# Long convolutions on sums and differences of mirrored tokens, with their units placed among projections

**Profile.** The page is one execution under the profiler, slowest core; times in us unless marked ns, Lnnn a source line. Parts: engine busy times, 40 slices in busy tenths (PEclk is TensorE's granted clock), DMA queues, the critical chain, the costliest instruction groups (busy, mean ns, idle before and its releaser), DMA issues.

```text
span 1591.5 us, 23435 instructions
## 1 busy us (share of the span) xinstructions
PE 1552.1 (98%) x9108; PEld 1335.1 (84%) x9108; DVE 1065.8 (67%) x1989; ACT 828.4 (52%) x1510; POOL 145.3 (9%) x142
## 2 busy tenths in 40 slices
PE   8999999999999999999999999999999999999998
PEld 7988999879878889878888888787888878888887
DVE  7688777786778768775593757516547855555674
ACT  6875555555666555453313456533336364545564
POOL 0110111110000304110000000000003010000010
PEclk9999999999999999999999999999999999999999
DMA  7576665565356545542102111224332324343333
GB/s 266 165 245 212 226 225 199 177 220 173 111 177 224 183 144 192 179 145 94 66 1 92 53 54 54 66 67 146 106 106 93 120 96 139 96 129 117 112 126 126
DMA packets 64207, 219.82 MB, mean 138 GB/s; under 512 B 8152, under 2 KB 10456, under 8 KB 63968
## 3 DMA queue, kind: packets, MB, share of 16 engines
q1 hardware_dynamic: 63104, 216.65, 40.9%
q10 hardware_dynamic: 992, 1.67, 0.4%
HBM read 217.19 MB, written 1.06 MB: 137 GB/s over the span
## 4 chain that ended last, share of the span: by engine, by line
PE 81%; DVE 10%; ACT 6%; issue 1%; DMA 1%; DVEq 0%; SPq 0%; ACTq 0%
PE PS L360 23%; PE PS L362 22%; PE PS L361 22%; PE PS L2907 3%; DVE WL L327 2%; ACT WH L310 2%; PE PS L2197 2%; PE PS L518 1%; PE PS L2264 1%; PE PS L2241 1%; PE PS L2016 1%; DVE X L491 1%; DVE TMP L483 1%; PE PS L2937 1%; PE PS L2251 1%
## 5 line engine op out<-in xcount | busy, mean ns | idle before, releaser
L327 DVE TENSOR_TENSOR WL<-RAWB,WH 128x1024 fp32r<-128x1024 f32 x345 | 425.4, 1236 | 221.6 <-ACT WH L310 216.0
L360 PE MATMUL PS<-RH,WH 128*128 128x256 f32 (+1 forms) x1560 | 496.9, 319 | 8.5 <-DVE RH L542 3.0
L361 PE MATMUL PS<-RH,WH 128*128 128x256 f32 (+1 forms) x1560 | 489.4, 314 | 0.0
L362 PE MATMUL PS<-RH,WL 128*128 128x256 f32 (+1 forms) x1560 | 489.4, 314 | 0.0
L310 ACT CAST WH<-RAWB 128x1024 fp32r<-128x1024 f32 x346 | 359.2, 1042 | 206.3 <-PE PS L362 195.5
L360 PEld LDWEIGHTS PS<-RH,WH 128*128 128x128 f32 x1560 | 297.7, 191 | 33.5 <-issue 5.5
L361 PEld LDWEIGHTS PS<-RH,WH 128*128 128x128 f32 x1560 | 297.8, 191 | 18.3 <-issue 0.2
L362 PEld LDWEIGHTS PS<-RH,WL 128*128 128x128 f32 x1560 | 297.5, 191 | 17.9
L360 PE MATMUL PS<-WH,RH 128*128 128x512 f32 (+1 forms) x768 | 304.5, 396 | 6.6 <-DVE WL L327 4.6
L361 PE MATMUL PS<-WL,RH 128*128 128x512 f32 (+1 forms) x768 | 296.6, 386 | 0.0
L362 PE MATMUL PS<-WH,RH 128*128 128x512 f32 (+1 forms) x768 | 296.3, 386 | 0.0
(11 more groups left out here) (370 smaller groups left out, 1621.4 us busy)
## 6 DMA issues: line engine op xcount, KB each, us to landing
RAWB<-ws SPq DMA_DIRECT2D x370, 512.0 KB, 3.5
AR<-ws SPq DMA_DIRECT2D x20, 512.0 KB, 5.0
X<-ws SPq DMA_DIRECT2D x4, 512.0 KB, 5.4
TMP<-gains SPq DMA_DIRECT2D x8, 256.0 KB, 4.2
AR<-stabilizers SPq DMA_DIRECT2D x16, 128.0 KB, 3.9
CS<-cs SPq DMA_DIRECT2D x1, 1472.0 KB, 7.9
X<-x SPq DMA_DIRECT2D x2, 512.0 KB, 4.0
AR<-dec ACTq DMA_DIRECT2D x2, 512.0 KB, 6.7
```

The costliest lines, as they stand in the source:

```text
L327: eng.e.tensor_tensor(k.WL[:, i % SPL, :], k.RAWB[:, i % RAW, :], k.WH[:, i % SPL, :].bitcast(F32), ALU.subtract).then_inc(*eng.done("wl", i))
L360: pe.e.matmul(o, wh, xh, start=first, stop=False)
L361: pe.e.matmul(o, wh, xl, start=False, stop=False)
L362: return pe.e.matmul(o, wl, xh, start=False, stop=last)
```

**Old kernel.**

- median of 3 runs: 1591.06 us (1590.79 to 1592.56)
- profiled execution, its time: 1593.22 us
- its span: 1591.5 us
- TensorE busy: 1552.1 us (98%)
- VectorE busy: 1065.8 us (67%)
- ScalarE busy: 828.4 us (52%)
- GpSimd busy: 145.3 us (9%)
- granted TensorE clock: 0.996
- VectorE product of 128x512, one operand in PSUM, in the convolution: 684 ns
- GpSimd sum of 128x512 (L3296): 1342 ns

**Computes.**

```python
def hyena_filter(n, w1, b1, freq, w2, b2, w3):
    f32 = jnp.float32
    t = jnp.linspace(0.0, 1.0, n, dtype=f32)[:, None]
    bands = jnp.linspace(1e-4, HY_BANDS - 1, HY_BANDS, dtype=f32)
    ang = (2.0 * math.pi / n) * jnp.arange(n, dtype=f32)[:, None] * bands
    z = jnp.concatenate([t, jnp.cos(ang), -jnp.sin(ang)], axis=-1)
    fr = freq.astype(f32)
    hdn = jnp.sin(fr * (z @ w1.astype(f32) + b1.astype(f32)))
    hdn = jnp.sin(fr * (hdn @ w2.astype(f32) + b2.astype(f32)))
    h = (hdn @ w3.astype(f32)).reshape(n, 2, HY_WIDTH)
    max_decay = math.log(HY_TARGET) / HY_SHORT_DECAY_PCT
    min_decay = math.log(HY_TARGET) / HY_LONG_DECAY_PCT
    deltas = jnp.linspace(min_decay, max_decay, HY_WIDTH, dtype=f32)
    h = h * jnp.exp(-t * jnp.abs(deltas))[:, None, :]
    two_sided = jnp.concatenate([h[:, 0], jnp.zeros((1, HY_WIDTH), f32), h[:0:-1, 1]], axis=0)
    return two_sided / jnp.sum(jnp.abs(two_sided), axis=0, keepdims=True)

def bidir_long_conv(u, filt):
    n = u.shape[1]
    uf = jnp.fft.rfft(u.astype(jnp.float32), n=2 * n, axis=1)
    ff = jnp.fft.rfft(filt, axis=0)
    return jnp.fft.irfft(uf * ff[None], n=2 * n, axis=1)[:, :n].astype(u.dtype)

def hyena_mixer(xv, conv_w, conv_b, f_w1, f_b1, f_freq, f_w2, f_b2, f_w3, hy_bias):
    n = xv.shape[1]
    x0, x1, v = _split(dw_conv(xv, conv_w, conv_b), (HY_WIDTH, HY_WIDTH, HY_WIDTH))
    filt = hyena_filter(n, f_w1, f_b1, f_freq, f_w2, f_b2, f_w3)
    g = v * x1
    return x0 * (bidir_long_conv(g, filt) + g * hy_bias.astype(g.dtype))
...
def even_mixer(...):
    xv_l, gh_l, q_l, k_l, v_l, ga_l = project(h_lat)   # project: _split(h @ w_in, EVEN_SPLITS)
    xv_c, gh_c, q_c, k_c, v_c, ga_c = project(h_ctx)
    ...
    y_lat = combine(hyena(xv_l), att_l, gh_l, ga_l)
    if need_ctx:
        y_ctx = combine(hyena(xv_c), block_attention(q_c, k_c, v_c), gh_c, ga_c)
```

**Patch.** Each channel's tokens are folded: token t plus and minus token 255 - t. The tables shrink to 128 folded tokens, so a transform takes one block of rows where it took two, and the inverse gives an even and an odd half of 128 columns, from whose sum and difference the tokens are put together. GpSimd folds (VectorE for the last block), and it adds the products of the spectra that VectorE added before. The filter's own transform works on even and odd lags: one matmul per frequency block in place of two, on input that GpSimd has scaled by the norm ahead of it; the skip term `hy_bias` is added to the filter at lag 0. The units' steps (`t` turn, `f` forward, `i` inverse) are laid among the projections (`p` x1 and cv, `x` x0), and four of the eight x0 projections move there from the stage's end. In the norm's root, constant factors are folded into other operations, so that an operation of VectorE drops out; ScalarE now waits for the constants there. The stabilizer transfers are issued by ScalarE's queue in place of SyncE's.

```diff
-    dve.wait_ge(*k.ACT.at(s, kind, tb, "ss", 0))
-    dve.e.tensor_scalar(v, c0, 1.0 / 1024, EPS, ALU.mult, ALU.add).then_inc(*dve.done(s, kind, tb, "v"))
-    dve.wait_ge(*dve.last())
-    dve.e.tensor_scalar(w, v, -0.5, None, ALU.mult).then_inc(*dve.done())
+    if not squared_by_dve(s, kind, tb):
+        dve.wait_ge(*k.ACT.at(s, kind, tb, "ss", 0))
+        dve.e.tensor_scalar(v, c0, EPS, None, ALU.add).then_inc(*dve.done(s, kind, tb, "v"))
...
+    first, second, scale, first_in, second_in = mean_parts(k, s, kind, tb)
+    r = stat(k, s, kind, tb)[3]
+    act.wait_ge(k.s_cs, 16)
+    act.wait_ge(*first_in)
+    act.wait_ge(*second_in)
+    act.e.activation(r, second, ACT.Ln, bias=first, scale=scale).then_inc(*act.done())
     act.wait_ge(*act.last())
-    act.e.activation(r, r, ACT.Exp, scale=-0.5).then_inc(*act.done(s, kind, tb, "r0"))
+    act.e.activation(r, r, ACT.Exp, bias=k.c_half, scale=-0.5).then_inc(*act.done(s, kind, tb, "r0"))
...
+    first, second, scale, first_in, second_in = mean_parts(k, s, kind, tb)
+    r, w = stat(k, s, kind, tb)[3:5]
+    dve.wait_ge(*first_in)
+    dve.wait_ge(*second_in)
+    dve.e.scalar_tensor_tensor(w, second, scale, first, ALU.mult, ALU.add).then_inc(*dve.done())
     dve.wait_ge(*dve.last())
     dve.wait_ge(*k.ACT.at(s, kind, tb, "r0"))
-    dve.e.tensor_scalar(w, w, r, r, ALU.mult, ALU.mult).then_inc(*dve.done())
+    dve.e.scalar_tensor_tensor(w, w, r, r, ALU.mult, ALU.mult).then_inc(*dve.done())
     dve.wait_ge(*dve.last())
-    dve.e.scalar_tensor_tensor(r, w, 1.5, r, ALU.add, ALU.mult).then_inc(*dve.done(s, kind, tb, "r"))
+    dve.e.scalar_tensor_tensor(r, w, 1.5, r, ALU.subtract, ALU.mult).then_inc(*dve.done(s, kind, tb, "r"))
...
-    elif p > 3:
-        f = p - 4
-        src = L.HP if f < 2 else L.HM
+    for f in {5: (1, 2), 6: (0,), 7: (3,)}.get(p, ()):
         b = k.ps.take(pe, s, "hf", c, f)
-        pe.wait_ge(*k.DVE.at(s, "sides", c, 1))
+        pe.wait_ge(*k.POOL.at(s, "scaled", c))
         pe.wait_ge(k.s_cs2, 16)
-        for n in range(2):
-            mm = pe.e.matmul(b, k.C("dft")[:, 512 * n + 128 * f:512 * n + 128 * f + 128], src[:, n, :], start=n == 0,
-                             stop=n == 1)
-        mm.then_inc(*pe.done(s, "hf", c, f))
+        pe.e.matmul(b, k.C("filt")[:, 128 * f:128 * f + 128], (L.HP if f < 2 else L.HM)[:, f % 2, :], start=True,
+                    stop=True).then_inc(*pe.done(s, "hf", c, f))
...
+    if p == 5:
+        act.wait_ge(*k.POOL.at(s, "scaled", c))
+        for f in (1, 2):
+            act.wait_ge(*k.DVE.at(s, "hf", c - 1, f))
+            act.wait_ge(*k.PE.at(s, "hf", c, f))
+            act.e.activation(L.FT[f - 1], k.ps.of(s, "hf", c, f), ACT.Copy).then_inc(*act.done(s, "hf", c, f))
+            k.ps.free(act, s, "hf", c, f)
...
+    if p > 5:
+        f, g = ((0, 1), (3, 2))[p - 6]
+        b, cc = k.ps.of(s, "hf", c, f), slice(512 * c, 512 * c + 512)
         dve.wait_ge(*k.PE.at(s, "hf", c, f))
-        dve.wait_ge(*k.DVE.at(s, "norm", c))
-        v.tensor_tensor(L.HF[:, f, 512 * c:512 * c + 512], k.ps.of(s, "hf", c, f), L.NI,
-                        ALU.mult).then_inc(*dve.done(s, "hf", c, f))
+        dve.wait_ge(*k.ACT.at(s, "hf", c, g))
+        v.tensor_tensor(L.HF[:, p % 2 * 2, cc], b, L.FT[g - 1], ALU.add).then_inc(*dve.done())
+        v.tensor_tensor(L.HF[:, p % 2 * 2 + 1, cc], b, L.FT[g - 1], ALU.subtract).then_inc(*dve.done(s, "hf", c, g))
...
+    if p in (3, 4):
+        cc = slice(256 * (p - 3), 256 * (p - 3) + 256)
+        pool.wait_ge(*k.DVE.at(s, "norm", c, p - 3))
+        for x in (L.HP, L.HM):
+            for n in range(2):
+                pool.e.tensor_tensor(x[:, n, cc], x[:, n, cc], L.NI[:, cc], ALU.mult).then_inc(*pool.done())
+    if p == 4:
+        pool.wait_ge(k.s_skip, 16 * (c + 1))
+        pool.wait_ge(*pool.last())
+        pool.e.tensor_tensor(L.HP[0:1, 0, :], L.HP[0:1, 0, :], L.FT[0][0:1, :], ALU.add).then_inc(*pool.done(s, "scaled", c))
...
-SPEC_STEPS = [(u, p) for u, p in rounds([3] * 4) if (u, p) != (0, 0)]
+CONV_STEPS = [(x[0], int(x[1])) for x in
+              "p0 p1 p2 p3 p4 t0 p5 f0 t1 p6 f1 i0 p7 i1 x0 t2 x1 f2 t3 x2 f3 i2 x3 i3".split()]
...
+def fold(k, eng, j):
+
+    L, s = Even2(k), "even2"
+    x, g = halves(k.sq.of(s, "x1", j)), L.G[:, j, :].rearrange("p (q n t) -> p q n t", q=2, n=2)
+    eng.wait_ge(*k.DVE.at(s, "x1cv", j))
+    for n, op in enumerate((ALU.add, ALU.subtract)):
+        eng.e.tensor_tensor(g[:, :, n, :], x[:, :, 0:128], x[:, :, 255:127:-1], op).then_inc(*eng.done(s, "g", j))
+    k.sq.free(eng, s, "x1", j)
...
+    for kind, j in CONV_STEPS:
+        q, c = SPEC_UNITS[j % 4]
+        if kind == "p":
+            project(k, pe, (s, "x1", j), "e_w_in", 8 + j, rhs, 512, ready)
+            if j == 0:
+                mod_turn_pe(k, pe, SEAM_BANKS[s][0])
+            project(k, pe, (s, "cv", j), "e_w_in", 16 + j, rhs, 512, ready)
+            if j == 0:
...
+        elif kind == "x":
+            project(k, pe, (s, "x0", j), "e_w_in", j, rhs, 512, ready)
+        elif kind == "t":
+            turn_unit_pe(k, pe, L, j)
+        elif kind == "f":
             pe.wait_ge(*k.DVE.at(s, "table"))
-            pe.wait_ge(*k.DVE.at(s, "gt", u, 1))
-            gh, gl = L.turned(k, u)
+            pe.wait_ge(*k.DVE.at(s, "gt", j, 1))
+            gh, gl = L.turned(k, j)
             for fb in range(2):
                 for part in range(2):
+                    n = fb ^ part
                     b = k.ps.take(pe, s, "u", q, c, fb, part)
-                    for n in range(2):
-                        mm = three(pe, b, L.forwards(k, n, 2 * part + fb), (gh[:, n, :], gl[:, n, :]), n == 0, n == 1)
+                    mm = three(pe, b, L.forwards(part, fb), (gh[:, n, :], gl[:, n, :]), True, True)
                     mm.then_inc(*pe.done(s, "u", q, c, fb, part))
         else:
-            rows = [L.SPC.of(s, q, c, 0, 0), L.SPC.of(s, q, c, 1, 0), L.SPC.of(s, q, c, 0, 1), L.C1.of(s, q, c, 1, 1)]
-            pe.wait_ge(*k.DVE.at(s, "spec", q, c))
-            for jj in range(4):
-                b = k.ps.take(pe, s, "y", q, 4 * c + jj)
-                for f in range(4):
-                    mm = pe.e.matmul(b[:, 0:256], rows[f][:, 128 * jj:128 * jj + 128], L.idft(f), start=f == 0, stop=f == 3)
-                mm.then_inc(*pe.done(s, "y", q, 4 * c + jj))
+            row = [[L.SPC.of(s, q, c, 0, 0), L.SPC.of(s, q, c, 0, 1)], [L.SPC.of(s, q, c, 1, 0), L.C1.of(s, q, c, 1, 1)]]
+            pe.wait_ge(*k.POOL.at(s, "spec", q, c))
+            for odd in (1, 0):
+                b = k.ps.take(pe, s, "y", q, c, odd)
+                for jj in range(4):
+                    cc = slice(128 * jj, 128 * jj + 128)
+                    for fb in range(2):
+                        mm = pe.e.matmul(b[:, cc], row[fb][fb ^ odd][:, cc], L.back(k, fb, fb ^ odd), start=fb == 0,
+                                         stop=fb == 1)
+                mm.then_inc(*pe.done(s, "y", q, c, odd))
             for name in ((0, 0), (1, 0), (0, 1)):
                 L.SPC.free(pe, s, q, c, *name)
             L.C1.free(pe, s, q, c, 1, 1)
...
+                for part, (dst, m0, m1) in enumerate(((a, hr, hi), (x, hi, hr))):
+                    y = L.YT.take(dve, s, q, c, fb, part)
+                    dve.wait_ge(*k.PE.at(s, "u", q, c, fb, 0))
+                    v.tensor_tensor(dst, ur, m0, ALU.mult).then_inc(*dve.done())
+                    dve.wait_ge(*k.PE.at(s, "u", q, c, fb, 1))
+                    v.tensor_tensor(y, ui, m1, ALU.mult).then_inc(*dve.done(s, "product", q, c, fb, part))
+                for part in range(2):
+                    k.ps.free(dve, s, "u", q, c, fb, part)
+        else:
+            e, o = halves4(k.ps.of(s, "y", q, c, 0)), halves4(L.OT.of(s, q, c))
+            g = L.G[:, 4 * c:4 * c + 4, :]
+            a = 256 * q
+            dve.wait_ge(*k.ACT.at(s, "y", q, c))
+            dve.wait_ge(*k.PE.at(s, "y", q, c, 0))
+            v.tensor_tensor(g[:, :, a:a + 128], e, o, ALU.add).then_inc(*dve.done())
+            v.tensor_tensor(g[:, :, a + 255:a + 127:-1], e, o, ALU.subtract).then_inc(*dve.done(s, "conv", q, c))
+            k.ps.free(dve, s, "y", q, c, 0)
+            L.OT.free(dve, s, q, c)
+            dve.wait_ge(*dve.last())
...
+    for kind, j in CONV_STEPS:
+        q, c = SPEC_UNITS[j % 4]
+        if kind == "p" and folds(k, j) is k.POOL:
+            fold(k, pool, j)
+        elif kind == "f":
+            for fb in range(2):
+                a, x = L.SPC.of(s, q, c, fb, 0), (L.C1 if fb else L.SPC).of(s, q, c, fb, 1)
+                for part, (dst, op) in enumerate(((a, ALU.subtract), (x, ALU.add))):
+                    pool.wait_ge(*k.DVE.at(s, "product", q, c, fb, part))
+                    pool.e.tensor_tensor(dst, dst, L.YT.of(s, q, c, fb, part), op).then_inc(*pool.done(s, "spec", q, c))
+                    L.YT.free(pool, s, q, c, fb, part)
...
-        x = k.at2.of(s, "x0", j)
```

(195 more changed lines are left out.)

87 lines of the change are left out of this document (50 added, 37 removed).

**Forecast.** The prediction took TensorE, busy 98% of the span, to set the end. Gains of 11, 14 and 7 us, together 31.6, against 2 us of losses: 1591.1 - 31.6 + 2 = about 1561 us, range 1555 to 1568.

**Effect.** Faster: a run takes 1.8% less time than it did.

The changed kernel takes 1562.47 us (median of 4 runs, 1561.97 to 1565.24) against 1591.81 us of the kernel before on the same chip: 29.3 us less, ratio 0.9818, interval 0.9803 to 0.9834. The forecast was 1561 us. On another chip the two gave 1561.66 and 1591.47 us (ratio 0.9811, 0.9796 to 0.9825).

A forecast was written before the change was run, and what follows sets the result against it.

The forecast's parts named there:

- Forward transforms, 11 us: In the convolution units, folded tokens need 12 matmuls a unit, 48 fewer over four units at 0.23 us: 11 us gained.
- inverse ones, 14 us: In the four units, inverse matmuls of 128 columns instead of 256: 6.91 to about 3.5 us a unit, 14 us gained.
- The units are covered by projections in between, only the last are tight: Spectra ready 7 to 9 us after their transform; projections of 5.5 us or inverses of 3.5 us fill in between.
- The feared way to slower: GpSimd late: four inverses wait 8 us each, each filter half 10 us; about 1611 us; slower given 0.03.
- Filter transform, 7 us gained, against 1 to 2 us of waits in each half: Filter stage: one matmul a block gains 7 us; GpSimd's nine scaling operations may hold TensorE 1 to 2 us a half.
- Stabilizer transfers on ScalarE's queue and the lighter norm, under 1 us: Norm arithmetic mostly off the path, and stabilizer rows on ScalarE's queue free SyncE's queue of waits: under 1 us.
- 2 us for all losses: Allowance for tight last units, filter waits and more changes between matmul kinds at some 0.1 us each: 2 us altogether.

**Why the prediction was right in its sum, and which of its steps were not.**

The change made the kernel 29.3 us faster (1562.47 us against 1591.81), where 30 us had been forecast. **The main cause is TensorE's time in the long convolutions.** Folding mirrored tokens halves the forward matmuls (96 to 48, 0.23 us each) and the columns of the inverse (6.91 to 3.57 us a unit), and TensorE had no idle time there to absorb them. In the trace after the change the matmuls ahead of that stretch start 1.3 us earlier than before, and those behind it 25.0 us earlier, once the four x0 projections that moved into it are taken out: 23.7 us are gained in it. With the same matmuls issued twice the kernel took 1587.24 us, its profiled span was 23.2 us longer, and TensorE was busy 115.90 of the stretch's 115.90 us.

- *Forward transforms, 11 us, and inverse ones, 14 us.* Right. From start to start four inverses with the change of matmul kind took 27.8 us before and 14.7 us after, 13.1 us; the forward ones fell by 10.9 us. (Four times 6.91 less four times 3.56 us, the row that the forecast took, is 13.4 and not 14.)
- *The units are covered by projections in between, only the last are tight.* Right: in the 92.8 us of the units TensorE was busy 92.66. GpSimd's last sum ended at 833.3 us, 7 us behind its transform, and the inverse that reads it began at 835.3. With the same steps put one after another TensorE waited 3.4 and 2.0 us, ran at half the clock behind both waits, and the kernel took 1570.56 us, a span 8.1 us longer. The feared way to slower, four inverses each waiting 8 us, came nowhere near.
- *Filter transform, 7 us gained, against 1 to 2 us of waits in each half.* The gain was sized rightly (8 matmuls of 0.86 us), the loss was not, and this is the step that failed. The forecast set GpSimd's nine operations against a step of 10.2 us. But the last five of them begin only when VectorE's second reciprocal is done, 3.9 us ahead of TensorE's arrival, and take 6.2 us. TensorE stopped 2.4 and 2.6 us, and behind the first stop the granted clock was 0.50. From start to start the first transforms of the two halves took 6.10 and 4.60 us where 1.72 each was their matmuls' time: 7.3 us lost, so that all the filter's transforms together took 13.8 us before and 14.1 us after. Another 0.7 us went between the two halves, for which no cause is shown. With these transforms moved one step later the kernel took 1555.43 us, a span 7.3 us shorter.
- *Stabilizer transfers on ScalarE's queue and the lighter norm, under 1 us.* Too small. With the transfers put back alone the kernel took 1567.79 us, and its trace lost 5.3 us where TensorE's 4.1 us wait for a weight chunk's low part was back (5.3 us by the medians of two chips as well; 3 us by the ratios to the kernel before on each chip, whose intervals overlap). In the kernel before, the list of what made TensorE wait had that wait, and the chain of work that ended last led to it from the two transfers of 3.15 and 2.91 us, 20 us ahead; neither was put into the sum. The root's shorter chain gave some 2 us in the first seams: the filter's stage began at 466.0 to 467.7 us in six traces with it and at 468.7 and 468.9 us in two without (1564.76 us with the old root against 1561.66 on one chip; intervals that overlap).
- *2 us for all losses.* That the total came out so close was luck: some 7 us were lost in the filter stage, for which the forecast itself had seen 2 to 4 and then allowed 2 for everything, and some 7 us were gained by the transfers and the root where under 1 had been expected.

The clock's part is measured in rows at both levels: full in the stretch before, 0.50 behind a stop of 2.4 us and again behind one of 4.1 us, where matmuls of 128x512 that are else 0.23 us apart lay 0.43 us apart. The Trainium skill, "TensorE: Matmul & The Clock Gate", under "What's actually happening", says that a gate "passes through only K out of every N clock pulses", by how busy TensorE has been; the two levels of the rows, 0.50 and 1.00, agree with it.

**What to carry to other kernels.**

Where TensorE had no idle time, an algebraic halving of its matmuls paid in full, as the vector work it called for was covered by other matmuls; price each of them from start to start. For work handed to a slower engine, take the distance from the end of its input to the arrival of TensorE, not the length of a step: here 3.9 us against 6.2, and one step later nothing was lost. Read the list of waits for every single long one before sizing a "small" part of a change: a 4.1 us wait named after a cast began as a 4.15 us wait of ScalarE for a transfer two engines away.

**What the runs showed that was not expected.**

- A stop of TensorE costs more than it lasts, but not always. The stop of 2.4 us ahead of the filter's first transform is in six traces: behind it the clock fell to 0.50 in five of them (1.7 us more in the changed kernel) and stayed at 1.00 in the one with the old root. Behind 2.6 us in the second half it stayed at 1.00 in all six, and behind 2.0 us in the run with the units one after another it fell to 0.51. What decides it is not shown.
- GpSimd's addition of the skip row, one partition of 512 elements, took 1.25 us, against 1.30 us for its sums of 128x512 in the convolution: leaving out 127 partitions saved next to nothing.
- VectorE and GpSimd slow each other. A chunk's low part took 1.22 us alone and 1.76 us while GpSimd scaled:

```profile
552.39 1.22 DVE L331 TENSOR_TENSOR WL<-RAWB,WH 128x1024 fp32r<-128x1024 f32 x1
...
555.47 1.76 DVE L331 TENSOR_TENSOR WL<-RAWB,WH 128x1024 fp32r<-128x1024 f32 x1
```

In the whole trace of the changed kernel the 281 low parts without GpSimd beside them took 1.16 to 1.23 us, the eight wholly beside its scalings 1.43 to 1.76 us, and the two beside the skip row and the sum behind it 2.46 and 2.66 us. GpSimd's scalings come in two kinds, shortest, median and longest in ns:

```profile
L2114 POOL TENSOR_TENSOR AR<-AR,TMP x16: 734/1248/1722, 546.9 to 652.3; 128x256 f32<-128x256 f32 x16
```

The eight that ran 1.1 us or more beside a low part took 1.70 to 1.72 us, the other eight 0.73 to 0.79. An estimate from these: at 0.75 us each, the four scalings and the skip row would take 4.3 us in place of 6.2, and most of TensorE's stop would be gone; no run shows it.

The Trainium skill, "GPSIMD Engine Reference", under "Specifications", says that GpSimd's SBUF interfaces are shared with VectorE and that there is contention with VectorE instructions that have two SBUF inputs; the low part has two, and its 0.54 us more agree.
